# mLSTM gate rows, gate sums and query/key sums of squares issued in smaller pieces between the weight strips of two mixer layers

### What is the reference?

```python
hx = rmsnorm(x, norm1_w) * (1 + sc1) + sh1
cu, mqkv, mo, mg, aq, ak, av, bg = split(h @ w_in)      # also for the context tokens
# mLSTM gates: 16 columns mg -> i and f gates of both directions
pre = mg + gate_b ; log_f = log_sigmoid(pre[f]) ; cum = cumsum(log_f)   # per direction and head
k = mk * MLSTM_HEAD_DIM ** -0.5
# attention: each head of 64 is normalised by its root mean square
q_x = rope(rmsnorm(aq, q_norm_w)) ; k_x = rope(rmsnorm(ak, k_norm_w))
```

### Which lines change?

On TensorE the four gate pieces go one each behind key strips 9, 10, 11 and 12. `qk_sums` is cut into three groups of tiles: (0, 1) between the second and third run of strip 21, (2, 3) behind strip 21, (4) between the first and second run of strip 22. On ScalarE each of keys(0) to keys(3) is followed by its gate copy, so Abs, Exp and Ln come behind keys(3). On VectorE low parts 16 and 17 come ahead of `gate_sums`; the taps that followed them stay behind it.

```diff
+                def project_strip(part, t, lo, branch=(), **ahead):
+                    name = (part, l) + branch + (t // 2,)
+                    take(name)
+                    strip_name = (part, l) + branch + (t,)
+                    u = unit(strip_name)
+                    i = split_strip(u[:, lo:TT], name, t % 2, lo, **ahead)
+                    i.then_inc(*pe.step(("full", strip_name), ("used", name), ("used_half", half_no[name, t % 2])))
...
-                project("mk", 1, 0)
                 for g in range(4):
+                    project_strip("mk", g, 0)
                     u = unit(("mg", l, g))
...
-                project("mk", 4, 0, 1)
+                project("mk", 4, 0, 2)
...
-                def qk_sums():
+                def qk_sums(tiles):
 
-                    u = unit(("qksum", l))
-                    for t in range(5):
+                    u = unit(("qksum", l)) if tiles[0] == 0 else ps[:, units[("qksum", l)], :]
+                    for t in tiles:
...
-                project_slot("mq", 0, lo)
-                qk_sums()
+                project_strip("mq", 0, lo, ahead_of_last=lambda: qk_sums((0, 1)))
+                qk_sums((2, 3))
+                project_strip("mq", 1, lo, ahead_of_lows=lambda: qk_sums((4,)))
...
-                keys(0)
-                keys(1)
                 for g in range(4):
+                    keys(g)
                     a.wait_ge(*when(full(("mg", l, g))))
...
-                for t in range(2, KT):
+                for t in range(4, KT):
                     keys(t)
...
-                for n in range(9, 16):
+                for n in range(9, 18):
                     low_part(mix_half + n)
-                    taps(4)
+                    if n < 16:
+                        taps(4)
                 gate_sums()
...
                 for n in range(16, 27):
-                    low_part(mix_half + n)
+                    if n > 17:
+                        low_part(mix_half + n)
```

More of the change, by code:

```diff
@@ L1183, in second_layer @@
                 values(1, range(KT))
+                def project_strip(part, t, lo, branch=(), **ahead):
[5 more added lines that the diff above has]
+                    i.then_inc(*pe.step(("full", strip_name), ("used", name), ("used_half", half_no[name, t % 2])))
                 def project_slot(part, s, lo, branch=()):
-                    name = (part, l) + branch + (s,)
-                    take(name)
                     for j in range(2):
[L1189 to L1192, removed]
+                        project_strip(part, 2 * s + j, lo, branch)
                 def project(part, n, lo, begin=0):
@@ L1249, in qk_sums @@
                             i = mm(u[:, at:at + 2], qk_sq(t)[:, b * P:(b + 1) * P], const("blk"))
-                    i.then_inc(*pe.step(("full", ("qksum", l))))
+                    if tiles[-1] == 4:
+                        i.then_inc(*pe.step(("full", ("qksum", l))))
                 def qk_spread():
```

### What does the profiler show before the change?

One profiled execution on the slowest core, in us unless ns is written; L12 is line 12 of the kernel. 1 busy time (PEld: TensorE's weight loads), 2 busy tenths in 40 slices (PEclk: granted clock), 3 DMA queues, 4 the chain that ended last, 5 costly groups with the idle time before them and its releaser, 6 DMA issues.

```text
span 2200.6 us, 33817 instructions
## 1 busy us (share of the span) xinstructions
PE 2145.8 (98%) x14082; PEld 1869.7 (85%) x14082; DVE 1673.6 (76%) x3056; ACT 963.8 (44%) x1563; POOL 110.6 (5%) x86
## 2 busy tenths in 40 slices
PE   5999999989999999999999999999999999999999
PEld 4998889979878877788888888858989889999999
DVE  5988979888588785557874999967459766777984
ACT  3457545666333453453223433311343546545542
POOL 0000000000000221210000000000000323000000
PEclk9999999999999999999999999999999999999999
DMA  9874477545131211135552455535442212664553
GB/s 344 271 247 135 163 248 242 154 154 173 59 96 41 75 58 39 39 105 158 196 172 96 135 192 195 197 118 184 147 117 89 83 59 68 200 208 158 184 171 125
DMA packets 280809, 324.53 MB, mean 147 GB/s; under 512 B 28496, under 2 KB 261456, under 8 KB 280528
## 3 DMA queue, kind: packets, MB, share of 16 engines
q1 hardware_dynamic: 280656, 322.36, 45.2%
HBM read 321.29 MB, written 1.05 MB: 146 GB/s over the span
## 4 chain that ended last, share of the span: by engine, by line
PE 88%; DVE 8%; ACT 2%; DMA 1%; issue 0%; POOL 0%; SPq 0%; ACTq 0%
PE ps L779 87%; DVE parts L2178 1%; DVE ring L2131 1%; DVE arena L2278 1%; PE ps L1314 1%; DMA ring<-w_in 1%; ACT w_high L1585 0%; ACT hT L1778 0%; DVE parts L2403 0%; DMA ring<-w_ada_t 0%; POOL parts L2077 0%; DVE parts L2585 0%; DVE arena L2617 0%; DVE arena L2744 0%; PE ps L1389 0%
## 5 line engine op out<-in xcount | busy, mean ns | idle before, releaser
L779 PE MATMUL ps<-parts,w_high 128*128 128x256 f32 (+2 forms) x6632 | 1141.7, 322 | 10.3 <-ACT w_high L1585 4.0
L779 PEld LDWEIGHTS ps<-parts,w_high 128*128 128x128 f32 (+1 forms) x6632 | 971.5, 189 | 120.9 <-issue 16.4
L779 PE MATMUL ps<-parts,parts 128*128 128x256 f32 (+1 forms) x3508 | 611.9, 316 | 6.1 <-POOL parts L2077 1.9
L779 PEld LDWEIGHTS ps<-parts,parts 128*128 128x128 f32 x3508 | 512.9, 190 | 54.5 <-DVE parts L2178 2.5
L1585 ACT ACTIVATE w_high<-ring 128x1024 fp32r<-128x1024 f32 (+2 forms) x442 | 439.6, 1012 | 257.9 <-PE ps L779 149.0
L2585 DVE TENSOR_TENSOR parts<-ring,w_high 128x1024 fp32r<-128x1024 f32 (+2 forms) x282 | 323.4, 1153 | 118.3 <-ACT w_high L1585 118.1
L2131 DVE CUSTOM_DVE_ANT_0 ring<-ring,c_rows,cols 128x1024 f32<-128x1024 f32 x144 | 182.9, 1279 | 23.3 <-DMA ring<-ada_w_t 8.8
L2077 POOL TENSOR_TENSOR parts<-ring,w_high 128x512 fp32r<-128x512 f32 x80 | 110.2, 1403 | 1761.3 <-ACT w_high L1585 1761.3
L779 PE MATMUL ps<-arena 128*64 128x256 f32 (+7 forms) x928 | 174.1, 394 | 1.0 <-DVE arena L2782 0.6
L2617 DVE SCALAR_TENSOR_TENSOR arena<-arena,cols 128x512 f32<-128x512 f32 (+1 forms) x240 | 159.4, 664 | 6.2
L779 PEld LDWEIGHTS ps<-arena 128*128 128x128 f32 (+2 forms) x928 | 118.0, 170 | 44.1 <-issue 20.0
(11 more groups left out here) (273 smaller groups left out, 1778.8 us busy)
## 6 DMA issues: line engine op xcount, KB each, us to landing
ring<-w_in SPq DMA_DIRECT2D x118, 1024.0 KB, 5.3
ring<-ada_w_t SPq DMA_DIRECT2D x48, 1024.0 KB, 4.9
ring<-ffn_w_up SPq DMA_DIRECT2D x44, 1024.0 KB, 5.1
ring<-w_ada_t SPq DMA_DIRECT2D x24, 1024.0 KB, 7.0
ring<-w_out SPq DMA_DIRECT2D x16, 1024.0 KB, 4.9
ring<-ffn_w_down SPq DMA_DIRECT2D x16, 1024.0 KB, 5.0
ring<-w_out SPq DMA_DIRECT2D x16, 512.0 KB, 4.7
ring<-w_mlstm_out SPq DMA_DIRECT2D x8, 1024.0 KB, 5.0
```

Of the source, the lines that this page charges most:

```text
L779: return tensor.matmul(o, a, b, start=first, stop=last)
```

### What were the times without the change?

| engine | busy us | share | instructions |
|---|---|---|---|
| PE | 2145.8 | 98% | 14082 |
| DVE | 1673.6 | 76% | 3056 |
| ACT | 963.8 | 44% | 1563 |
| POOL | 110.6 | 5% | 86 |

### What did the forecast say?

PE, busy 98% of the span, was taken to bound the kernel. Layer 0 at -0.9 + 1.7 = +0.8 and layer 1 at +2.2 gave +3.0 us, 2201.3 us; range 2195.0 to 2206.0.

### Did it help?

Run time stayed within half a per cent, up by 0.16%.

The kernel after took 2203.34 us (median of 22 runs, 2199.32 to 2207.47), the kernel before beside it 2201.16 us (22 runs, 2193.91 to 2205.04). The ratio is 1.0016, 95% interval 1.0009 to 1.0023: 3.5 us slower, 2.0 to 5.1 (the means of the two sets of runs differ by as much, the medians by 2.2 us). The forecast was 3.0 us. The profiled execution took 2203.06 us, of which 2201.3 are the span; its mean clock is 0.991 as before, though the falls stand elsewhere.

What follows compares the result with a forecast made beforehand.

Steps and rivals of the forecast that it cites:

- Term 1: Behind gate records and sums of squares, both layers: all four half-clock falls go, together 6.8 us.
- Rival B: Strips 21 and 22: the sums in pieces still bring the clock down; +5.8 us, 2204.1 us, chance 0.19.
- Term 2: Gate pieces on PE: three more boundaries cost 0.6 us in a layer (0 to 0.9); the sums' pieces cost 0.
- Term 3: Layer 0, strip 18: low part 18 late behind high part 15 and Ln, PE waits 2.2 us; layer -0.9 us.
- Term 4: Layer 1: PE waits 2.4 us at strip 18, 0.2 each at 19 to 21, 1.7 at 24; +2.2 us.
- term 5: Clock behind the new waits at strip 18: a fall costing 1.7 us in layer 0, nothing in layer 1.
- `qk_turn` as a bound: Layer 1's upper bound: +3.2 us if `qk_turn` is also late behind DVE's norms.
- rival A: Layer 0: the clock holds behind the new wait; +1.3 us, 2199.6 us, chance 0.20.
- C: Strip 18: low part 18 isn't late, so the clock gain stays; -5.6 us, 2192.7 us, chance 0.15.
- D: Gates and sums: the clock falls as before and waits come on top; +2.2 and more per layer, above 2205, chance 0.08.

Runs made afterwards that it cites:

- the best kernel: The changed kernel with gate pieces inside strip 10, Exp and Ln directly behind them, eight taps (twelve more in layer 1) moved into DVE's wait; ratio 0.9972, 2193.28 us.
- the control: The kernel before with nothing but eight taps moved into DVE's wait for high part 13; ratio 0.9994, 2199.47 us.

### Why was the prediction right?

The time (3.5 us slower for 3.0), the gain by the clock and the place of the new waits were right, but the closeness of the sum is in part luck. In the profiled execution layer 0 came out 0.8 us better than forecast (0.0 for +0.8) and layer 1 3.4 us worse (3.9 + 1.7 = 5.6 for 2.2). Over the runs layer 1's part is some 3.7 us, 1.5 worse. And the cause named for the waits was half the cause, as told under terms 3 and 4.

**Term 1, the four falls: right.** The clock is 1.00 in every window where the earlier trace rows had 0.54 to 0.68. The difference between DVE's order alone (1.0038) and the whole change (1.0016) is what the pieces on PE bring: 0.22%, 4.8 us with some 3 us either way; terms 1 and 2 had 6.8 - 1.2 = 5.6. The mean clock of every run says the same without a trace. It averages 0.9922 over the 22 runs of after and 0.9906 over the 35 runs of the kernel before that were taken with the first experiments, so 2200 x 0.0016 = 3.5 us less was lost to half clock, the new falls counted in. With that the change must have cost 3.5 + 3.5 = 7.0 us elsewhere. The ledger has 2.10 + 2.97 + 0.54 + 0.45 = 6.1 us of longer waits, and the boundaries below. What the prediction didn't see is that a fall at such a place comes in most executions and not in all: it took each as certain from one profile. Over all eleven profiles, one for each kernel:

| stretch | falls in layer 0 | falls in layer 1 |
|---|---|---|
| gate block undivided | 3 of 5 | 5 of 6 |
| gates in pieces | 0 of 6 | 0 of 5 |
| sums undivided | 4 of 4 | 4 of 5 |
| sums in groups | 0 of 7 | 2 of 6 |

That is 16 of 20 against 2 of 24. Rival B's mechanism exists, then, at the sums of layer 1, in two of six profiles. The two that show it are the two without the gate pieces; whether that matters is open.

**Term 2, the boundaries: too small.** The pieces of layer 0 stand 6.65 us apart (618.09, 624.74), not 6.51: 1.21 us each over the strip's 5.44, not 1.07. Three of them put the last piece, and the Ln and low part 15 behind it, 0.42 us later. The sums' pieces in layer 0, taken at 0, cost some 0.4: from strip 18 to `mcol` the gain is 1.3, not 1.7. The dense runs behind a piece explain 0.25 of it, 1.94 us from start to start (690.43 to 692.37) for 1.81, twice:

```profile
690.43 2.11 PE L779 MATMUL ps<-parts,w_high 128*128 128x512 f32 x8
692.37 1.84 PE L779 MATMUL ps<-cst,arena 128*128 128x2 f32 x16
694.08 2.09 PE L779 MATMUL ps<-parts,w_high 128*128 128x512 f32 x8
696.01 0.95 PE L779 MATMUL ps<-cst,arena 128*128 128x2 f32 x8
```

**Term 3, low part 18 in layer 0: right in path and size.** From the start of low part 15 (646.92) to the end of 18 (669.14 + 1.22) it is 23.44 us for 23.31; the wait is 2.10 for 2.2. The second run comes at +1.3 for +0.8, and the 0.42 above is nearly all of that. But the claim that the lateness came from high part 15 queued behind the Ln was half the truth: with the Ln out of the way 1.68 of the 2.10 us stay, from DVE's new order.

**Term 4, layer 1: the place right, the size 1.2 us short.** Low part 18 was done at 1678.36 + 1.22 + 1.55 = 1681.1 for 1679.9. Of the difference 0.4 is term 2's, and 0.56 a wait that the term left out, low part 17 for its high part, the tie that the experiments found. It ends last, so in layer 1 this tie sets the lateness, and not the forecast's path through the Ln:

```profile
1663.58 1.23 DVE L2589 TENSOR_TENSOR parts<-ring,w_high 128x1024 fp32r<-128x1024 f32 x1 [0.56 <-ACT w_high L1590]
...
1678.36 1.22 DVE L2589 TENSOR_TENSOR parts<-ring,w_high 128x1024 fp32r<-128x1024 f32 x1
...
1700.53 1.22 DVE L2589 TENSOR_TENSOR parts<-ring,w_high 128x1024 fp32r<-128x1024 f32 x1
```

From 18 to 24 it is 22.17 us for 22.27, so strip 24 is late by that same amount: +3.4 for +2.2. It waits 0.54 and not 1.7 us, and the forecast waits of 0.2 us at strips 19 to 21 don't show, since PE had lost 1.7 us in the fall behind the first wait, which the later waits took up, as term 5 had it for this layer.

**Left out: `mcol` in layer 1.** I had cover for DVE's late work in layer 0 (5.83 us) and named `qk_turn` as a bound in layer 1, without looking at the copy behind `mcol`. There DVE had 1.76 us of slack before (first row) and none after (second):

```profile
1719.79 0.23 DVE L2723 COPY arena<-ps 128x64 f32<-128x64 f32 x1 [1.76 <-PE ps L1288]
...
1722.16 0.21 DVE L2729 COPY arena<-ps 128x64 f32<-128x64 f32 x1
```

PE's wait grew from 0.41 to 0.86 us, and behind it the clock fell, 1.7 us. In the eleven profiles this fall stands in the four with a wait of 0.85 to 0.87 us (after and three experiments), and in none of the seven with 0.41.

**Term 5: the size right, the place not.** In layer 0 no fall came in the profiled execution (rival A's picture); with the change in layer 0 only, it did. Over the profiles with such a wait (1.68 to 2.10 us in layer 0, 2.97 in layer 1) it came in 1 of 5 in layer 0 and in 3 of 4 in layer 1. So the 1.7 us taken for layer 0 were mostly not there, and the forecast's sum holds because layer 1 cost more. The first block was a poor guide to layer 0: a fall stands at its four long waits in 41 of 44 cases over the eleven profiles. Why the wait in layer 0 seldom brings one is open. In layer 1 the fall at the wait shows at strip 24 as forecast, with no cost beyond DVE's lateness.

**The rivals.** A gave the clock in layer 0 right for this execution; its time, 1.7 us below the forecast, wasn't reached for layer 1's sake. C's 5.6 us were half reached with the taps moved (2.4 us), and the best kernel, which also has the gate pieces inside strip 10 and twelve more taps moved, came to 6.2 (3.5 to 8.6). D is refuted by the windows and by the clock of the 22 runs.

### What carries over to other kernels?

When work is reordered on an engine that isn't the bound, write out for every instruction behind the moved one the latest of its producers, also those that had slack in the old order: low part 17 was ahead of time until the gate sums stood behind it. If a waiting engine has independent work later in its list, put that into its long wait; here eight moved taps turned the change from 3.5 us slower to 2.4 us faster, and with the gate pieces inside strip 10 moved taps took 3.1 us slower to 6.2 us faster. And count a clock fall from one profile as an expectation, not as a fixed cost.

### What did the hardware show that I hadn't expected?

**Falls of the clock differ between executions of the same instructions.** Over the 35 runs of the kernel before the mean clock goes from 0.987 to 0.993, 13 us of lost time between the ends. The profiles show where: in the table above, and with a wait of 2.10 us (none) against one of 2.09 us (a fall) in layer 0. In the first block, which no edit touches, the first long wait (1.91 us) has a fall behind it in eight of the eleven profiles. The control's window is one of the three without, for the 0.52 of the earlier trace rows:

```profile
211.50:217.00 5.50, 4.36 (x34) 3.73 (x35) 3.51 (x5) 5.47 (x11) 0.00 (x0) 1.00 0.35 121
```

A fall costs 1.7 us, and some stretches had two or three in a row (3.4 us at the sums of layer 0 in two profiles, 5.1 in the control). The Trainium skill (TensorE: Matmul & The Clock Gate, section "HAM oscillation") ties re-throttling to waits of TensorE between bursts; the falls at gates and sums came with PE busy throughout, and the cases above show that the instruction stream alone doesn't decide.

**The last FFN ran at one of two paces.** The same stretch of before and then of after, the clock at 1.00 and PE busy throughout:

```profile
2060.00:2090.00 30.00, 30.00 (x257) 30.00 (x256) 27.66 (x49) 16.16 (x27) 0.00 (x0) 1.00 0.59 189
```

```profile
2060.00:2090.00 30.00, 30.00 (x267) 30.00 (x266) 29.22 (x51) 16.36 (x27) 0.00 (x0) 1.00 0.60 195
```

30 us hold 257 matmuls or 267, a pitch of 117 or 112 ns. Four profiles show 267 (after, gate pieces without grouped sums, the best kernel, layer 0 only), seven show 257, and the kernels differ in nothing there. What sets the pace is open; DMA share and clock are alike. With one profile for each kernel it can't even be told whether it goes by execution or by kernel. It is worth about 4 us of span, as much as the whole result, which is why two profiles couldn't have told it.
